# Forgetting attention with two heads' scores on the row halves of the array

## What was changed

Queries and keys lose the zeroed halves and the extra row: a tile holds the two heads of a pair, one on rows 0 to 63 and the other on rows 64 to 127, and each score product goes over 64 rows. The products of a pair are issued one after the other: the first three blocks go to banks 0, 1, 1 for one head and 3, 4, 4 for the other, and the fourth block of both heads goes to bank 2, in turn. Turned weights use banks 6 and 7 alternately, and the outputs use bank 5. The decay is written to DRAM once, each head's row is spread from there to 128 partitions by four DMAs (1,280 columns, 655 KB in all) into one of four buffers, GpSimd adds the causal mask to the last 128 columns of the four blocks, and VectorE's maximum adds this tile to the scores. The sync engine issues the spreads of heads 0 to 3 ahead of the load of the output weights and the rest behind it. VectorE normalises a query or key tile in one instruction where it took two. The semaphores of the later feed-forward stages are shared between two layers.

```diff
 # tensor engine
+        def score(f, p, j):
+            i, bank, b0 = BLOCKS[p][j]
+            K_, r = (i + 1) * P, slice(p * HD, (p + 1) * HD)
+            if j == 3:
+                if f or p:
+                    e.wait_ge(e_s, 4 * (2 * f + p))
+            elif f:
+                e.wait_ge(e_s, 4 * (2 * f - 2 + p) + (1, 3, 3)[j])
+            mm = e.matmul(k.bank[bank][:, b0:b0 + K_], q[r, f, i * P:K_], kT[r, f, 0:K_], start=b0 == 0, stop=True,
+                          skip_group_check=True)
+            if j != 1:
+                mm.then_inc(s_full[p], 1)
+
+        def scores(f):
+            for j in range(3):
+                for p in range(2):
+                    score(f, p, j)
+            score(f, 0, 3)
 
         def turn(n):
             e.wait_ge(p_s, 4 * n + 4)
-            for j, (bank, pairs, c0, c1) in enumerate(turns):
-                if n:
-                    e.wait_ge(pt_s, 3 * (n - 1) + j + 1)
+            for j, (pairs, c0, c1) in enumerate(turns):
+                m = 3 * n + j
+                if m >= 2:
+                    e.wait_ge(pt_s, m - 1)
                 for d, (kb, i) in enumerate(pairs):
-                    mm = e.transpose(k.bank[bank][:, d * P:(d + 1) * P],
+                    mm = e.transpose(k.bank[6 + m % 2][:, d * P:(d + 1) * P],
...
         for n in range(HEADS + 4):
-            if n < HEADS:
-                scores(n)
+            if n < HEADS and n % 2 == 0:
+                scores(n // 2)
             if 0 <= n - 2 < HEADS:
                 turn(n - 2)
+            if n < HEADS and n % 2 == 0:
+                score(n // 2, 1, 3)
             if n >= 4 and n % 2 == 0:
                 values((n - 4) // 2)
 # vector engine
         def maxima(n):
-            for j, (i, bank, b0, c0) in enumerate(blocks):
-                e.wait_ge(s_full, 3 * n + bank + 1)
+            e.wait_ge(masked_s, n + 1)
+            for j, (i, bank, b0) in enumerate(BLOCKS[n % 2]):
+                e.wait_ge(s_full[n % 2], 3 * (n // 2) + FULL[j])
...
-                op = e.tensor_tensor_reduce(b, b, causal[:, (3 - i) * P:4 * P], scale=-1.0, scalar=-NEG, op0=ALU.add, op1=ALU.min,
+                op = e.tensor_tensor_reduce(b, b, bias[n % 4][:, i, (3 - i) * P:4 * P], scale=-1.0, scalar=-NEG, op0=ALU.add,
...
 # GpSimd
+        def mask(n):
+            e.wait_ge(bias_put[n % 2], 64 * (n // 2 + 1))
+            ends = bias[n % 4][:, :, 3 * P:4 * P]
+            e.tensor_tensor(ends, ends, k.mask_le[:, :].rearrange("p (o n) -> p o n", o=1).to_broadcast([P, 4, P]),
+                            ALU.add).then_inc(masked_s, 1)
 # sync engine
+    def spread(sp, n):
+        if n >= 4:
+            sp.wait_ge(max_s, 3 * (n - 3))
+        if n >= 2:
+            sp.wait_ge(masked_s, n - 1)
+        for i in range(4):
+            K_ = (i + 1) * P
+            sp.dma_start(bias[n % 4][:, i, 4 * P - K_:4 * P], decay_rows[n, 0:K_].partition_broadcast(P)).then_inc(bias_put[n % 2], 16)
```

More of the change, by code:

```diff
@@ L917, in build @@
         k.mlp_relu = sem("mlp_relu_ready")
+        k.ffn_tap, k.ffn_conv, k.ffn_silu = (sem("ffn_" + n) for n in ("tap_ready", "conv_ready", "silu_ready"))
         k.sq_added = sem("sq_added")
@@ L1085, in load_weights @@
         copies, _ = k.weights.units[u]
+        if u in k.ahead:
+            k.ahead[u](sp)
         if u in k.hold:
@@ L1853, in stage_fox @@
     at = 0
-    q = k.work(at, KT, 2, SEQ); at += KT * 2 * SEQ
-    kT = k.work(at, KT, 2, SEQ); at += KT * 2 * SEQ
+    q = k.work(at, KT, SEQ); at += KT * SEQ
+    bias = [k.work(at + i * 4 * SEQ, 4, SEQ) for i in range(2)]; at += KT * SEQ
+    kT = k.work(at, KT, SEQ); at += KT * SEQ
+    bias += [k.work(at + i * 4 * SEQ, 4, SEQ) for i in range(2)]; at += KT * SEQ
     v = k.work(at, 4, D); at += 4 * D
@@ L1864, in stage_fox @@
     nm, tot, rt = k.rs[:, 0:64], k.rs[:, 64:128], k.rs[:, 128:192]
[L1865 to L1874, removed]
+    rsq = k.sq
+    decay_rows = k.nc.dram_tensor("fox_decay_rows", (HEADS, SEQ), F32).ap()
+    zero, f_s, c_s, raw_s, qk_s, masked_s = (k.sem("fox_" + n) for n in (
+        "h_zeroed", "f_logit", "decay_ready", "raw_ready", "qk_ready", "bias_masked"))
+    bias_put = [k.sem(f"fox_bias_put{i}") for i in range(2)]
+    s_full = [k.sem(f"att_scores{p}") for p in range(2)]
+    p_s, t_full, o_full, e_s, pt_s, max_s, o_s = (k.sem("att_" + n) for n in (
+        "p_ready", "turned", "o_full", "exp_done", "pt_ready", "max_ready", "o_read"))
+    BLOCKS = (((3, 0, 0), (2, 1, 0), (0, 1, 3 * P), (1, 2, 0)), ((3, 3, 0), (2, 4, 0), (0, 4, 3 * P), (1, 2, 0)))
+    FULL = (1, 2, 2, 3)
+    turns = ((((0, 0), (0, 1), (0, 2), (0, 3)), 0, 512),
+             (((1, 1), (1, 2), (1, 3), (3, 3)), 512, 1024),
+             (((2, 2), (2, 3)), 1024, 1280))
     put = {0: 0, 1: 512, 3: 896, 2: 1024}
-    at_p = {i: c0 for i, bank, b0, c0 in blocks}
-    start_early = k.psum.base["fox_out"] % NB < 2
+    at_p = {3: 0, 2: 512, 0: 896, 1: 1024}
+    start_early = k.psum.base["fox_out"] % NB in (0, 3)
     T = [k.ring[:, 0:KH, KT + i, 0:hw] for i in range(3)]
@@ L1889, in stage_fox @@
     vsum_s = [weight_steps(k, 1) for n in range(2)]
-    v_raw, v_s, diff_s, causal_s = (k.sem("fox_" + n) for n in ("v_added", "v_scaled", "difference_kept", "causal_made"))
+    v_raw, v_s, diff_s, kept_s = (k.sem("fox_" + n) for n in ("v_added", "v_scaled", "difference_kept", "decay_kept"))
     def v_col(n, quarter):
@@ L1937, in pe @@
             was_read(e, k, g)
-        e.wait_ge(qk_s, 3 * KT)
-        e.wait_ge(c_put, 32)
-        def scores(n):
-            for j, (i, bank, b0, c0) in enumerate(blocks):
-                K_ = (i + 1) * P
-                if n:
[L1945 to L1950, removed]
+        e.wait_ge(qk_s, 2 * KT)
+        def score(f, p, j):
[15 more added lines that the diff above has]
+            score(f, 0, 3)
         def turn(n):
             e.wait_ge(p_s, 4 * n + 4)
-            for j, (bank, pairs, c0, c1) in enumerate(turns):
-                if n:
-                    e.wait_ge(pt_s, 3 * (n - 1) + j + 1)
+            for j, (pairs, c0, c1) in enumerate(turns):
+                m = 3 * n + j
+                if m >= 2:
+                    e.wait_ge(pt_s, m - 1)
                 for d, (kb, i) in enumerate(pairs):
-                    mm = e.transpose(k.bank[bank][:, d * P:(d + 1) * P],
+                    mm = e.transpose(k.bank[6 + m % 2][:, d * P:(d + 1) * P],
                                      pr[:, n % 3, at_p[i] + kb * P:at_p[i] + (kb + 1) * P], k.ident[:, :])
@@ L1965, in values @@
                 e.wait_ge(v_s, 16)
-            if f >= 2:
-                e.wait_ge(o_s, f - 1)
+            if f:
+                e.wait_ge(o_s, f)
             for kb in range(4):
@@ L1970, in values @@
                     h = 2 * f + p
-                    mm = e.matmul(k.bank[6 + f % 2][p * HD:(p + 1) * HD, kb * P:SEQ], v[:, kb, h * HD:(h + 1) * HD],
+                    mm = e.matmul(k.bank[5][p * HD:(p + 1) * HD, kb * P:SEQ], v[:, kb, h * HD:(h + 1) * HD],
                                   pT[:, h % 3, put[kb]:put[kb] + SEQ - kb * P], start=kb == 0, stop=kb == 3,
@@ L2012, in need @@
         def need(e, t):
-            e.wait_ge(qk_s, t + 1 if t < KT else KT + 2 * (t - KT + 1))
+            e.wait_ge(qk_s, t + 1)
         for n in range(NQ):
@@ L2018, in act @@
             keep_first(e, k, f"fox_qk{n}", 0, tq, hw)
[L2019 to L2023, removed]
             if n:
@@ L2052, in exps @@
         def exps(n):
-            for j, (i, bank, b0, c0) in enumerate(blocks):
-                K_ = (i + 1) * P
-                e.wait_ge(max_s, 3 * n + bank + 1)
+            for j, (i, bank, b0) in enumerate(BLOCKS[n % 2]):
+                K_, c0 = (i + 1) * P, at_p[i]
+                e.wait_ge(max_s, 3 * n + FULL[j])
                 if n >= 3:
@@ L2065, in copies @@
                     e.wait_ge(o_full, (n - 3) // 2 + 1)
-                e.copy(pT[:, n % 3, c0:c1], k.bank[bank][:, 0:c1 - c0]).then_inc(pt_s, 1)
-        e.wait_ge(qk_s, 3 * KT)
+                e.copy(pT[:, n % 3, c0:c1], k.bank[6 + (3 * n + j) % 2][:, 0:c1 - c0]).then_inc(pt_s, 1)
+        e.wait_ge(qk_s, 2 * KT)
         for n in range(HEADS + 2):
@@ L2088, in decay @@
             e.tensor_tensor_scan(c[0:HEADS, :], az[0:HEADS, :], zf[0:HEADS, :], 0.0, ALU.mult, ALU.add).then_inc(c_s, 1)
-            e.wait_ge(zero, 4)
             link(e, k, e.tensor_scalar(k.small[:, 42:43], pcol(k, "fox_q_gain"), HD ** -0.5, None, ALU.mult))
@@ L2128, in normed @@
                 e.wait_ge(root_s, t + 1)
[L2129 to L2139, removed]
+                o_, by = (q[:, t, :], k.small[:, 42:43]) if t < KT else (kT[:, t - KT, :], pcol(k, "fox_k_gain"))
+                e.scalar_tensor_tensor(o_, raw[:, t % 8, :], by, rsq[:, t % 2, 0:SEQ], ALU.mult, ALU.mult).then_inc(qk_s, 1)
         for n in range(NQ):
@@ L2152, in dve @@
         keep_roots(e, k, "fox_roots", rspans)
-        e.wait_ge(qk_s, 2 * KT)
+        e.wait_ge(qk_s, 4 * (NQ - 1))
```

(56 more changed lines are left out.)

## What the kernel has to compute

```python
def fox_mixer(h, w_in, b_f, q_gain, k_gain, w_out):
    u = h @ w_in
    q, k, v, f_logit = jnp.split(u, [D_MODEL, 2 * D_MODEL, 3 * D_MODEL], axis=-1)
    ...
    q = rms_norm(heads(q), q_gain)
    k = rms_norm(heads(k), k_gain)
    v = heads(v)
    log_f = jax.nn.log_sigmoid((f_logit + b_f).astype(jnp.float32))
    c = jnp.cumsum(log_f, axis=1).transpose(0, 2, 1)
    ...
        s = jnp.einsum('bhqd,bhkd->bhqk', qb, k).astype(jnp.float32) * scale
        s = s + cb[..., :, None] - c[:, :, None, :]
        s = jnp.where(k_pos[None, :] <= q_pos[:, None], s, NEG_INF)
        p = jax.nn.softmax(s, axis=-1)
        return jnp.einsum('bhqk,bhkd->bhqd', p.astype(v.dtype), v)
```

## Where the time went without the edit

| what | value |
|---|---|
| median of three runs | 2886.38 us (2884.45 to 2891.37) |
| the profiled execution, its time | 2891.06 us |
| the profiled execution, its span in the profile | 2889.0 us |
| TensorE busy over the span | 98% |
| VectorE, ScalarE, GpSimd busy over the span | 65%, 26%, 12% |
| first and last start of a score product | 747.3 and 813.0 us |
| TensorE in 680 to 747 us (end of the projections) | 64.87 of 67 us busy |
| granted TensorE clock in all stretches from 590 to 860 us | 1.00 |

### One profiled run, no edit

How to read it: one execution, slowest core, us unless ns; L and a number is a source line. 1 busy time by engine, 2 the same in 40 slices (tenths; PEclk the granted TensorE clock), 3 DMA queues, 4 the chain that set the end, 5 groups by cost and what they waited for, 6 DMA issues and landing times.

```text
span 2889.0 us, 41909 instructions
## 1 busy us (share of the span) xinstructions
PE 2842.4 (98%) x17485; PEld 2424.5 (84%) x17485; DVE 1873.2 (65%) x2656; ACT 755.8 (26%) x1410; POOL 349.6 (12%) x382
## 2 busy tenths in 40 slices
PE   9999999999999999999999999999999999999999
PEld 8888888888678888888788888888888867888888
DVE  5577765466677774554776588888545435888753
ACT  1513410022532430012456621212010373211201
POOL 0312000130003000010033210111110021111101
PEclk9999999999999999999999999999999999999999
DMA  4222131322012313121200032222222100222320
GB/s 144 65 86 98 63 113 59 103 74 88 30 40 78 116 60 117 59 88 48 64 2 4 26 109 88 88 87 82 81 88 88 59 1 30 88 88 88 110 80 29
DMA packets 190054, 209.85 MB, mean 73 GB/s; under 512 B 9524, under 2 KB 182668, under 8 KB 189868
## 3 DMA queue, kind: packets, MB, share of 16 engines
q1 hardware_dynamic: 189676, 207.11, 22.2%
q10 hardware_dynamic: 192, 0.08, 0.0%
HBM read 205.04 MB, written 2.10 MB: 72 GB/s over the span
## 4 chain that ended last, share of the span: by engine, by line
PE 91%; DVE 6%; ACT 2%; issue 1%; POOL 0%; DVEq 0%; ACTq 0%; POOLq 0%
PE pp L277 57%; PE pp L497 9%; PE pp L151 7%; PE pp L275 3%; PE pp L3683 2%; PE pp L2889 1%; DVE arena L360 1%; PE pp L1947 1%; PE pp L2872 1%; PE pp L3660 1%; PE pp L2400 1%; PE pp L3717 1%; PE pp L2843 1%; PE pp L1971 1%; PE pp L1958 1%
## 5 line engine op out<-in xcount | busy, mean ns | idle before, releaser
L277 PE MATMUL pp<-arena 128*128 128x256 f32 (+2 forms) x7952 | 1743.2, 382 | 8.4 <-DVE arena L1579 2.2
L277 PEld LDWEIGHTS pp<-arena 128*128 128x128 f32 x7952 | 1507.6, 190 | 241.7 <-issue 5.8
L497 PE MATMUL pp<-arena 128*128 128x256 f32 x1248 | 269.7, 379 | 0.0
L497 PEld LDWEIGHTS pp<-arena 128*128 128x128 f32 x1248 | 236.7, 190 | 32.8
L372 ACT COPY arena<-pp 128x512 f32<-128x512 f32 (+2 forms) x54 | 31.4, 581 | 680.6 <-PE pp L277 576.9
L151 PE MATMUL pp<-arena 128*128 128x256 f32 (+2 forms) x928 | 206.4, 384 | 1.7 <-DVE arena L1302 1.7
L151 PEld LDWEIGHTS pp<-arena 128*128 128x128 f32 (+1 forms) x928 | 173.7, 188 | 33.0 <-DMA arena<-in_lru_w_in_dram 1.7
L1324 POOL TENSOR_TENSOR sq<-sq 128x512 f32<-128x512 f32 (+2 forms) x41 | 70.3, 1716 | 829.4 <-ACT sq L1315 826.3
L3439 ACT ACTIVATE arena<-arena,par 128x528 f32<-128x528 f32 (+1 forms) x88 | 67.5, 814 | 380.4 <-DVE arena L3471 380.4
L360 DVE TENSOR_TENSOR arena<-arena 128x256 f32<-128x256 f32 (+8 forms) x148 | 153.5, 1056 | 5.6 <-POOL arena L3515 2.4
L3515 POOL TENSOR_TENSOR arena<-arena 128x528 f32<-128x528 f32 (+1 forms) x44 | 70.7, 1607 | 489.0 <-DVE arena L3483 489.0
(11 more groups left out here) (430 smaller groups left out, 3147.6 us busy)
## 6 DMA issues: line engine op xcount, KB each, us to landing
arena<-in_ffn_up_dram SPq DMA_DIRECT2D x44, 1024.0 KB, 5.1
arena<-in_mlp_w_dram SPq DMA_DIRECT2D x40, 1024.0 KB, 6.5
arena<-in_mlp_w_dram SPq DMA_DIRECT2D x48, 512.0 KB, 4.3
arena<-in_ffn_down_dram SPq DMA_DIRECT2D x16, 1408.0 KB, 7.4
arena<-in_fox_w_in_dram SPq DMA_DIRECT2D x12, 1024.0 KB, 5.3
arena<-in_lru_w_in_dram SPq DMA_DIRECT2D x8, 1024.0 KB, 6.6
arena<-in_lru_w_out_dram SPq DMA_DIRECT2D x4, 1024.0 KB, 5.0
arena<-in_fox_w_out_dram SPq DMA_DIRECT2D x4, 1024.0 KB, 5.2
```

The costliest lines, as they stand in the source:

```text
L277: return pe.matmul(k.pp[seventh(k, name, n, i) % NB][:, j, 0:hw], stationary[i][:, kk, j * P:(j + 1) * P], moving[i][:, kk, :], start=kk = ...
L497: mm = pe.matmul(bank[:, j * GW:(j + 1) * GW], w[:, kk, j * P:(j + 1) * P], x[:, kk, :], start=first and j == 0 and kk == 0, stop=kk == 1, ...
```

## Expected

TensorE was taken to bound the attention pipeline, with a 9.05 us loop keeping the old pair period; about 1 us in the tail and 1 to 2 us before the pipeline sum to 3 us less. Predicted 2883 us, range 2874 to 2891.

## On the chip

Change in run time: +0.49%.

| | before | after |
|---|---|---|
| median of six runs | 2888.62 us (2884.45 to 2891.37) | 2903.51 us (2900.62 to 2905.68) |
| ratio after / before | | 1.0049, 95% interval 1.0039 to 1.0060 |
| span of the profiled execution | 2889.0 us | 2898.3 us |
| first score product to first product of the output projection | 747.37 to 824.83, 77.5 us | 745.83 to 832.80, 87.0 us |
| one pair of heads in the steady part | 9.0 us | 9.94 us |

The kernel is slower by 0.49%, 14.9 us by the medians. The two profiled spans differ by only 9.3 us. The profiled execution of the kernel after was the fastest of its six; that of the kernel before (2891.06 us) lay 2.4 us above its median, and it has two stretches at a lower clock (0.83 in 10 to 20 us, 0.85 in 150 to 160 us), ahead of anything that was changed, where the kernel after has 1.00.

What follows compares the result with a forecast made beforehand.

Steps and rivals of the forecast that it cites:

- which loop sets the pace: Attention pair: even head's maximum, exponentials, first copy, values, odd head's turning and next scores form a loop of 9.05 us.
- the side-by-side scores gain nothing by themselves: Attention scores: a pair's scores fall from 4.7 to about 2.9 us, but the gain goes into idle TensorE time.
- the size of that loop, 9.05 us forecast: Attention pair: the loop's terms, from 3.14 us maximum-to-copies to 1.16 us scores-to-maximum, give 9.05 us, the old period.
- the turning of the odd head, taken as 1.15 us: Loop term in the attention pair: transposing the odd head's weights on TensorE takes 1.15 us.
- The odd head's fourth block: Loop term in the attention pair: the fourth score block takes 0.45 us.
- the two last transpositions: Loop term in the attention pair: two transpositions after the first copy take 0.25 us.
- a clock taken as constant: Attention pipeline: the side-by-side gain becomes idle TensorE time; the prediction names no clock change and no cost for it.
- a gain of 1 to 2 us ahead of the pipeline: Before the attention pipeline: VectorE drops 16 instructions, which saves 1 to 2 us.
- 1 us in the tail: End of the attention pipeline: the last two heads start together, which saves about 1 us.
- the spread at 3.4 us a head: Decay DMA: 655 KB a head at 1,024 KB in 5.3 us costs about 3.4 us, within 4.5 us a head.
- The forecast's rival for a slower kernel, the spread as the pace: Attention: spread and mask take 5.5 us a head, 12 heads at 1 us more, 2898 us; chance of slower 0.10.

## Review

### Why the prediction was wrong

**The main cause.** Three groups of turned weights went from three PSUM banks to two, so that TensorE, which takes its instructions in order, waits inside the turning of every head for ScalarE's copy of the first group. With that wait removed and the work kept, most pairs fell from 9.94 to 8.6 us, the attention stage from 87.0 to 78.7 us and the ratio to the kernel before from 1.0049 to 1.0013: about 10 of the 14 us. The same two banks, put alone into the kernel before, lengthened a pair from 9.0 to 12.7 us and the run by 21 us.

**Right: which loop sets the pace, and that the side-by-side scores gain nothing by themselves.** The forecast said that the even head's exponentials, the copy, the values and the next turning form a loop that TensorE's saved time can't shorten. The profile shows just that chain. The row halves do run side by side: 14 score records in 2.4 us, where one head's eight took 2.4 us; a pair's scores cost 3.1 instead of 4.7 us, and the difference is idle time.

**Wrong: the size of that loop, 9.05 us forecast against 9.94.** The step that failed is one term of the sum, the turning of the odd head, taken as 1.15 us, its length when no bank is waited for. But the same bank rule that was applied to the even head holds within the odd head too: eight transpositions, a copy, then two more, 1.70 us from 780.03 to 781.73. This makes 0.55 us of the 0.89. The odd head's fourth block (0.63 us for 0.45) and the two last transpositions (0.37 for 0.25) make another 0.30, and the remaining terms nearly cancel. Five pairs, from the start of the third pair's scores to that of the eighth's, at 0.94 us over the old 9.0 are 4.7 us of the 9.5 that the stage grew.

**Wrong: a clock taken as constant.** This is the second step that failed, a cost put at nothing. The forecast let the saved time become idle time of TensorE and gave that no price. In the kernel after the granted clock falls to 1.2 GHz in two stretches of the stage. Two of the five pairs are longer for it: 11.27 us, with 14 score records in 3.8 us for 2.4, and 11.58 us, with a values product in 3.6 us for 2.4. That is 1.3 and 1.6 us, 3.0 in all, over 9.94. The last 1.8 us of the 9.5 arise before the third pair's scores, where TensorE waits 2.3 us for a copy and then runs at the lower clock for some microseconds; no run separates the two. With ten useless transpositions in each even head's wait, and the loop still at 9.94 us, both long pairs went, and the median fell from 2903.51 to 2897.9 us, though the stage is only 1.8 us shorter in its profile. The mean clocks of all runs point the same way: 0.993 to 0.995 in the kernel after, 0.996 to 0.998 with the useless work, and 0.997 to 0.999 in nearly all runs of the kernel before. The medians differ by 14.9 us and the two profiles, from the norm's sums on, by 12.6; what the difference consists of wasn't traced.

**Wrong: a gain of 1 to 2 us ahead of the pipeline and 1 us in the tail.** The 16 instructions that VectorE saves brought nothing that shows. Instead the start got 1.8 us longer: GpSimd, freed of clearing tiles, made a copy that collided with a VectorE sum on the path (2.06 instead of 1.22 us), and the projection then began at a lower clock. No run took this away. The tail, from the start of the last pair's scores to the output projection, is 19.6 us in both kernels: its turnings wait for copies as well. Without the turning wait and the later spreads it took 18.3 us, so the gain of 1 us was there to be had.

**Wrong, but without effect here: the spread at 3.4 us a head.** The forecast took the time to landing of 1,024 KB of weights for a rate. It doesn't hold: 256 KB of replicated row land in 6.9 us, with the head's three other transfers under way, and two heads need 9.3 to 10.0 us with issues and mask (measured in the run without the turning wait), close to the pair's own 9.94. Leaving out 12 of 16 spreads changed nothing (2902.81 us). With the turning wait gone, the same omission took the ratio from 1.0013 to 0.9998, about 4 us; of the 3.8 us in the stage 1.7 were a values product at the lower clock behind a longer wait, and that the spread brought this about is argued, not shown. The forecast's rival for a slower kernel, the spread as the pace, named the right side and the wrong cause.

**What is open.** With both out of the way the stage takes 74.9 us against 77.5 before, and a pair 8.63 us; TensorE then waits 8.4 us in all for bank 2, which both heads' fourth blocks use. No run gave the fourth blocks a bank each, so what this costs isn't shown. Placing the third turned group into the free half of bank 2 wasn't tried, since VectorE and ScalarE read that bank at the same time; the Trainium skill, "PSUM — Partial Sum Buffer", section "PSUM bank collisions raise a hardware error", says that two engines on one bank and quadrant collide even at different columns. No run here shows it.

### What to carry to other kernels

When work on an engine is made shorter by using more PSUM banks, count what the banks served before: a place taken from a stage that hands results to another engine turns its slack into a wait, and in an in-order stream that wait holds up everything behind it. Walk the whole loop with the new rule at each place where the rule applies, not only at the first. And look at what stood beside the removed work: a buffer-filling transfer or an engine that is suddenly free can become the next pace, or collide with a neighbour.

### What the runs showed of the hardware that wasn't expected

- Replicating a row from DRAM to 128 partitions is slow for its bytes: 256 KB in 6.9 us (median of 16, with 384 KB of the same head under way beside it), against 5.4 us for 1,024 KB of weights.
- The clock isn't told by the busy share or the longest wait alone. In the kernel after, pairs with the same work and the same wait of 1.49 us follow each other, TensorE busy for 3.51 us of 5: one stretch (785 to 790 us) has a clock of 0.71, the ones at 775 and 795 us have 1.00. The kernel before with two turning banks was busy for 3.4 us of 5 over long stretches, with waits up to 1.6 us, and kept 1.00 until the tail of the stage, where it fell to 0.77. What tells these apart is open.
- Useless work can pay: with 1.1 us of transpositions in each even head's wait, the loop at 9.94 us as before, the median was 5.6 us lower (ratio to the kernel before 1.0033 for 1.0049).
